# Expert answers weighted at the gate and summed in one DRAM array by accumulating scatters

## The diff under test

The routing weight of each token is put on the expert's gated rows, not on the answers in the last stage: the weights are cut into three bfloat16 parts and go through the same one-hot products that make the token lists, into `wsl`. The scatter adds into `expert_sums`, one row for each token, by a DMA with an accumulating write; that array is zeroed by GpSimd's transfers during the mixer stage. A token's two experts are of one group, and experts are now taken from the four groups in turns, so that they stand at least four apart. The last stage loads one row for each token instead of two, all nine loads ahead, without the weighting and the sum, and is unrolled.

```diff
-    out_dram = nc.dram_tensor("expert_outs", [2 * TOK, D], F32).ap()
+    f_dram = nc.dram_tensor("expert_sums", [TOK, D], F32).ap()
...
+        def expert(s, oct_):
+            return oct_ * (RING // NGR) + ((s % NGR) * EPG + s // NGR)
...
 # SP, last stage
-            def load_y(q, slot, uses, looped):
-                wait(sp, f_made, q - 3)
-                ...
-                sp.dma_start(yg[0:r, slot].rearrange("p k d -> p (k d)"), src).then_inc(Y_IN[slot][0], 16)
-            for q in range(4):
-                load_y(q, q, 0, False)
+            for q in range(NQ):
+                if q == 0:
+                    sp.dma_start(yg[0:NS, 0, :], f_dram[SEQ:TOK, :]).then_inc(F_IN[0][0], 16)
                 else:
+                    sp.dma_start(yg[:, q, :], f_dram[(q - 1) * P:q * P, :]).then_inc(F_IN[q][0], 16)
...
 # GpSimd, mixer stage, in each of eight steps
+                pool.dma_start(f_dram[0:SEQ, :].rearrange("(t h p) d -> t p h d", h=2, p=64)[bass.ds(q, 1)]
+                               .rearrange("t p h d -> (t p) h d"),
+                               zero[64:P, :].unsqueeze(1).to_broadcast([64, 2, D])).then_inc(f_zeroed, 16)
...
 # GpSimd, expert stage
             def answer(n, s):
                 wait_apart(pool, ysb_made, n + 1, pool_passed)
-                pool.indirect_dma_start(out_dram, bass.IndirectOffsetOnAxis(idx[s % IX][:, 1:2], 0),
-                                        ysb[:, s % 2, :], None,
-                                        bounds_check=2 * TOK - 1, oob_is_err=False).then_inc(eo_out[s % 2], 16)
+                pool.indirect_dma_start(f_dram, bass.IndirectOffsetOnAxis(idx[s % IX][:, 0:1], 0),
+                                        ysb[:, s % 2, :], None, bounds_check=TOK - 1, oob_is_err=False,
+                                        compute_op=ALU.add).then_inc(eo_out[s % 2], 16)
...
 # ScalarE, last stage: one pass over the row, no weighting
-                act.activation(f1[0:r, s % 2, :], yg[0:r, s, 0, :], ACT.Copy, scale=wts[0:r, bass.ds(q, 1), 0]
-                               ).then_inc(f1_made, 1)
-                act.activation(fj[0:r, par, :], ff[0:r, par, :], ACT.Square, accum_out=ss[0:r, par:par + 1]
+                act.activation(fj[0:r, q % 2, :], yg[0:r, q, :], ACT.Square, accum_out=fss[0:r, q:q + 1]
                                ).then_inc(sum_made, 1)
...
 # VectorE, routing: three bfloat16 parts of the weights
+                link(dve.tensor_copy(wpart[0][:, :, :], both))
+                link(dve.tensor_tensor(wrest[:, :, :], both, wpart[0][:, :, :], ALU.subtract))
+                link(dve.tensor_copy(wpart[1][:, :, :], wrest[:, :, :]))
+                link(dve.tensor_tensor(wpart[2][:, :, :], wrest[:, :, :], wpart[1][:, :, :], ALU.subtract))
+                spread(1)
+                link(spread(2))
+                spread(0).then_inc(w_mask, 1)
+            def weight_lists():
+                dve.wait_ge(list_mm, len(BATCH) + 1)
+                for out, at in ((wsl, PS[:, 7, 2 * NE:5 * NE]), (none, PS[:, 5, 0:3 * NE])):
+                    x = dve.tensor_reduce(out[:, :], at.rearrange("p (a e) -> p e a", e=NE), AX_X, ALU.add)
+                link(x)
+                link(dve.tensor_tensor(wsl[:, :], wsl[:, :], none[:, :], ALU.add))
...
 # VectorE, expert stage
-                    dve.tensor_tensor(act_rows[:, par, :], PS[:, 2 + par, FE:2 * FE], sil[:, :], ALU.mult
-                                      ).then_inc(act_made, 1)
+                    dve.scalar_tensor_tensor(act_rows[:, par, :], PS[:, 2 + par, FE:2 * FE],
+                                             wsl[:, bass.ds(expert(s, oct_), 1)], sil[:, :], ALU.mult, ALU.mult
+                                             ).then_inc(act_made, 1)
...
 # VectorE, last stage
-                dve.scalar_tensor_tensor(ff[0:r, par, :], yg[0:r, s, 1, :], wts[0:r, bass.ds(q, 1), 1],
-                                         f1[0:r, par, :], ALU.mult, ALU.add).then_inc(f_made, 1)
-                dve.scalar_tensor_tensor(fo[0:r, par, :], ff[0:r, par, :], rstd[0:r, par:par + 1], g2,
-                                         ALU.mult, ALU.mult).then_inc(f_scaled, 1)
+                dve.scalar_tensor_tensor(out, yg[0:r, q, :], frs[0:r, q:q + 1], g2, ALU.mult, ALU.mult
+                                         ).then_inc(f_scaled, 1)
```

More of the change, by code:

```diff
@@ L120, in trunk_step @@
         END = nc.sbuf_usable_end // 32 * 32
-        keep = Place(nc, BASE, BASE + 11264)
+        keep = Place(nc, BASE, BASE + 12288)
         ident = keep("ident", [P, P], F32)
+        vec_at = keep.at
         vecT = keep("vecT", [P, 4 * KD], F32)
+        cT_at = keep.at
         cT = keep("cT", [P, KD, NC], F32)
@@ L134, in trunk_step @@
         A1T = keep("A1T", [P, KD, NC], F32)
+        keep.at += 736
         mod_end = keep.at
@@ L178, in trunk_step @@
         is_row = keep("is_row", [P, 1], F32)
-        lst = keep("lst", [P, NE, 2], U32)
+        lst = keep("lst", [P, NE], U32)
         idx = [keep(f"idx{i}", [P, 2], U32) for i in range(IX)]
@@ L213, in trunk_step @@
         none_u = v("none_u", [P, NQ * NE * 2], U32)
+        wsl = Place(nc, cT_at, c_at)("wsl", [P, NE], F32)
         early = Place(nc, keep.end, lo_at)
@@ L258, in trunk_step @@
         ptail = f("ptail", [P, NG, PST], F32)
+        zero = Place(nc, f.at, END)("zero", [P, D], F32)
         bias = f("bias", [NC, 2, 2 * CH], F32)
@@ L304, in trunk_step @@
         eix = wt("eix", [P, NB, 8], U32)
+        wt = Place(nc, spare_at + 16 * D, big.at)
         oh12 = wt("oh12", [P, NB, 2, 8], F32)
@@ L307, in trunk_step @@
         none = wt("none", [P, NE], F32)
-        wt = Place(nc, c_at, c_end)
+        wt = Place(nc, vec_at, cT_at)
+        wpart = [wt(f"wpart{i}", [P, NB, 2], BF16) for i in range(3)]
+        wrest = wt("wrest", [P, NB, 2], F32)
+        wt = Place(nc, c_at, mod_end)
         m12 = wt("m12", [P, NB, 2, NE], F32)
@@ L311, in trunk_step @@
         oh_pos = wt("oh_pos", [P, NB * 2, P], BF16)
-        rowid = Place(nc, c_end, mod_end)("rowid", [P, NB, 2, 2, NE], BF16)
+        rowid = Place(nc, wt.at, mod_end)("rowid", [P, NB, 2, 5, NE], BF16)
         RING = 8
@@ L344, in trunk_step @@
         e = Place(nc, keep.end, big.at)
-        yg = e("yg", [P, 4, 2, D], F32)
-        f1 = e("f1", [P, 2, D], F32)
-        ff = e("ff", [P, 2, D], F32)
+        yg = e("yg", [P, NQ, D], F32)
         fj = e("fj", [P, 2, D], F32)
-        fo = e("fo", [P, 2, D], F32)
+        FO = 4
+        fo = e("fo", [P, FO, D], F32)
+        e = Place(nc, c_end, mod_end)
+        fss, fms, frs = [e(n, [P, NQ], F32) for n in ("fss", "fms", "frs")]
         PS = ctx.enter_context(nc.psum_tensor("PS", [P, 8, 512], F32))
@@ L422, in trunk_step @@
         o_out = sem("o_out")
-        f1_made = sem("f1_made")
-        f_made = sem("f_made")
+        f_zeroed = sem("f_zeroed")
+        w_mask = sem("w_mask")
         f_scaled = sem("f_scaled")
         fo_made = sem("fo_made")
-        y_out = sems("y_out", 2)
         vec_in = sem("vec_in")
@@ L502, in trunk_step @@
         X_IN = (16 * ((NQ + 1) // 2), 16 * (NQ // 2))
-        Y_IN = ((x_in[0], 2 * X_IN[0]), (x_in[1], 2 * X_IN[1]), (mt_in[0], X_IN[1]), (mt_in[1], X_IN[1]))
+        F_IN = ((x_in[0], 2 * X_IN[0]), (x_in[1], 2 * X_IN[1]), (mt_in[0], X_IN[1]), (mt_in[1], X_IN[1]),
+                (w_in_rows[0], 32), (w_in_rows[1], 32), (w_inn[0], 160), (w_inn[1], 144), (w_inn[2], 144))
+        Y_OUT = tuple((s, 16 * (HD // 2)) for s in vf_in + vfs_in)
+        def expert(s, oct_):
+            return oct_ * (RING // NGR) + ((s % NGR) * EPG + s // NGR)
         THIRD = TOK // 3
@@ L515, in trunk_step @@
         POS_AT, CNT_AT = NB * NL, NB * (NL + NE)
-        NONE_AT = float(2 * P)
+        NONE_AT = float(P)
         ROUTE_STEP = [b[-1] + 3 for b in BATCH]
@@ L707, in w_step, with load_gate_up @@
                     load_x(q + 1, 1 - par, looped)
-            def load_gate_up(n, s):
+            def load_gate_up(n, s, oct_):
                 wait(sp, gu_mm, n - (RING - 1))
-                one = bass.ds(n, 1)
+                one = bass.ds(expert(s, oct_), 1)
                 sp.dma_start(wgu[s][:, 0], w_exp_gate[0, one].rearrange("a (p k) f -> p (a k) f", k=KD)
@@ L716, in load_gate_up, with load_down @@
                              ).then_inc(we_in[s], 16)
-            def load_down(n, s):
+            def load_down(n, s, oct_):
                 wait(sp, down_mm, n - (RING - 1))
-                sp.dma_start(wd[s][:, :], w_exp_down[0, bass.ds(n, 1)].rearrange("a f d -> f (a d)")
+                sp.dma_start(wd[s][:, :], w_exp_down[0, bass.ds(expert(s, oct_), 1)].rearrange("a f d -> f (a d)")
                              ).then_inc(we_in[s], 16)
             def load_expert(n):
-                load_gate_up(n, n)
-                load_down(n, n)
+                load_gate_up(n, n, 0)
+                load_down(n, n, 0)
             load_x(0, 0, False)
@@ L736, in _ @@
                 load_expert(n)
```

(117 more changed lines are left out.)

17 lines of the change are left out of this document (9 added, 8 removed).

## The computation

```python
top_v, top_i = lax.top_k(sel, TOP_K_IN_GROUP)
top_w = jax.nn.softmax(top_v, axis=-1) * p_g
expert_id = g_idx[..., None] * EXPERTS_PER_GROUP + top_i
combine = jnp.sum(jax.nn.one_hot(expert_id, N_EXPERTS) * top_w[..., None], axis=2)
gate = jnp.einsum("btd,edf->btef", h, w_exp_gate)
up = jnp.einsum("btd,edf->btef", h, w_exp_up)
act = jax.nn.silu(gate) * up * combine[..., None]
f = jnp.einsum("btef,efd->btd", act, w_exp_down)
...
x = x + gt2 * rms_norm(f, g_post_ffn)
```

## Where the time went without the edit

| what | before |
|---|---|
| median of 3 runs | 946.92 us |
| the profiled execution: its own time, its span | 950.83 us, 949.2 us |
| mean granted TensorE clock | 0.945 |
| TensorE busy | 844.3 us (89%) |
| VectorE busy | 506.0 us (53%) |
| ScalarE busy | 337.3 us (36%) |
| GpSimd busy | 171.4 us (18%) |
| DMA: bytes, mean rate | 166.10 MB, 175 GB/s |
| queue q0 (GpSimd's own): packets, MB, share of 16 engines | 10656, 21.53 MB, 6.2% |

### Its profile

One profiled execution on the slowest core, in us unless ns is written; L12 is line 12 of the kernel. 1 busy time (PEld: TensorE's weight loads), 2 busy tenths in 40 slices (PEclk: granted clock), 3 DMA queues, 4 the chain that ended last, 5 costly groups with the idle time before them and its releaser, 6 DMA issues. The chain is left out here.

```text
span 949.2 us, 13336 instructions
## 1 busy us (share of the span) xinstructions
PE 844.3 (89%) x5016; PEld 726.9 (77%) x5016; DVE 506.0 (53%) x646; ACT 337.3 (36%) x386; POOL 171.4 (18%) x258
## 2 busy tenths in 40 slices
PE   7999999999999999999999889999449999999500
PEld 3368889999999999999999658888448877787300
DVE  0377785483442515344251565566647666676286
ACT  2343322311331312312131413332236666767352
POOL 2023330000000000000000021100234444453132
PEclk9999999999999999999999999999559999999855
DMA  9802215703544151424315157443669999993284
GB/s 337 318 11 69 88 67 175 226 1 108 174 131 156 52 179 48 155 68 157 128 53 198 35 174 267 133 134 134 258 219 327 348 328 341 332 347 145 76 317 185
DMA packets 111132, 166.10 MB, mean 175 GB/s; under 512 B 11911, under 2 KB 83687, under 8 KB 110039
## 3 DMA queue, kind: packets, MB, share of 16 engines
q1 hardware_dynamic: 96471, 138.64, 42.3%
q0 software_dynamic: 10656, 21.53, 6.2%
q10 hardware_dynamic: 3960, 5.33, 1.7%
HBM read 147.94 MB, written 34.40 MB: 192 GB/s over the span
## 5 line engine op out<-in xcount | busy, mean ns | idle before, releaser
L1905 PE MATMUL PS<-hT_hi,w_hi 128*128 128x344 f32 x672 | 146.7, 327 | 0.0
L1905 PE MATMUL PS<-hT_lo,w_hi 128*128 128x344 f32 x672 | 142.7, 320 | 0.0
L1905 PE MATMUL PS<-hT_hi,w_lo 128*128 128x344 f32 x672 | 141.6, 319 | 0.0
L1905 PEld LDWEIGHTS PS<-hT_hi,w_hi 128*128 128x128 f32 x672 | 112.4, 188 | 3.4 <-issue 3.4
L1905 PEld LDWEIGHTS PS<-hT_lo,w_hi 128*128 128x128 f32 x672 | 113.6, 189 | 0.0
L1905 PEld LDWEIGHTS PS<-hT_hi,w_lo 128*128 128x128 f32 x672 | 111.9, 188 | 0.0
L1393 DVE TENSOR_TENSOR w_lo<-wraw,w_hi 128x1024 fp32r<-128x1024 f32 x28 | 34.2, 1221 | 85.0 <-ACT w_hi L1065 84.8
L2123 PE MATMUL PS<-wgu_hi,hgT_hi 128*128 128x256 f32 x256 | 75.9, 297 | 0.0
L1747 DVE TENSOR_TENSOR wgu_lo<-wgu,wgu_hi 128x2048 fp32r<-128x2048 f32 x32 | 73.3, 2290 | 0.8 <-ACT wgu_hi L1224 0.8
L2123 PE MATMUL PS<-wgu_hi,hgT_lo 128*128 128x256 f32 x256 | 73.2, 286 | 0.0
L2123 PE MATMUL PS<-wgu_lo,hgT_hi 128*128 128x256 f32 x256 | 73.1, 285 | 0.0
(11 more groups left out here) (249 smaller groups left out, 1477.7 us busy)
## 6 DMA issues: line engine op xcount, KB each, us to landing
ada_raw<-in_w_ada_dram SPq DMA_DIRECT2D x16, 1024.0 KB, 7.0
wgu<-in_w_exp_gate_dram SPq DMA_DIRECT2D x32, 512.0 KB, 5.4
wgu<-in_w_exp_up_dram SPq DMA_DIRECT2D x32, 512.0 KB, 12.0
wd<-in_w_exp_down_dram SPq DMA_DIRECT2D x32, 512.0 KB, 15.3
wraw<-in_w_in_dram SPq DMA_DIRECT2D x28, 512.0 KB, 6.8
adaV<-in_w_ada_dram SPq DMA_DIRECT2D x8, 1024.0 KB, 10.1
yg<-expert_outs SPq DMA_DIRECT2D x8, 1024.0 KB, 6.5
merged<-mg POOLq DMA_DIRECT2D x8, 516.0 KB, 3.0
```

Source lines behind the costliest of these rows:

```text
L1905: mm = pe.matmul(PS[:, REGION[region] + t, 0:THIRD], a[hslot][:, k, :], b[:, k, t * THIRD:(t + 1) * THIRD], start=(k == 0 and j == 0), sto ...
```

## Timing with the edit

New time over old: 1.0209, so slower.

| what | before | after |
|---|---|---|
| median | 948.49 us (4 runs) | 968.36 us (4 runs, 964.5 to 970.5) |
| ratio to before, 95% interval | | 1.0209 (1.0182 to 1.0236) |
| span of the profiled execution | 949.2 us | 965.5 us |
| start of the first answer's copy (`ysb`) | 716.0 us | 718.0 us |
| from there to the start of the last answer's copy | 175.8 us | 202.8 us |

The three differences, +2.0, +27.0 and -12.7 us, make the 16.3 us between the two spans. (The median before is of four runs here; the prediction started from three, 946.92 us.) The rows on the first and the last answer's copy rest on these lines, before and after: ScalarE's 32 copies of answers, with the start of the first and of the last.

The account below looks back on a forecast made before the run. TensorE and the scatters' round were taken to limit the expert stage almost equally, row loads and vector and scalar passes the last stage. 946.9 - 18 + 10 + 1 = 940, then 937 us as TensorE hides part; range 926 to 966.

Parts of the forecast that it names:

- The addend is read beside weight loads that fill the engines: Expert stage: an accumulating scatter must read the row it adds to before writing, beside weight loads already filling the DMA engines.
- the ring of eight weight buffers runs ahead and can give way: Expert stage: the weights' ring runs ahead and can yield to the scatters' extra reads; no time was added for it.
- after 850 us the DMA share is only 0.35: Late expert stage: DMA share is only 0.35 after 850 us, so bandwidth alone is not exceeded by much.
- The scatter's time stands in the round of two answer buffers: Expert stage: a buffer is free only once its scatter has landed, so longer scatters add about 10 us in all.
- 1 us for each of eleven pairs of experts: Expert stage: 1 us more on each scatter for some eleven pairs, about 10 us all told.
- TensorE would hide a part: Expert stage: part of the longer scatter is hidden by TensorE's own limit, taking the sum from 940 to 937 us.
- The last stage shrinks by 18 us: Last stage: nine loads half as large, issued at once, and two vector passes a tile; about 30 us against 47.9.
- the vector passes' 2.53 us: Last stage: VectorE keeps two passes a tile, 1.30 + 1.23 = 2.53 us, 22.8 us for nine tiles.
- Routing 1 us, zeroing 0: Routing's small VectorE operations, mostly under the first gather, cost 1 us; zeroing lies where DMA has room, 0.
- The strongest way to the other side: Expert stage: scatter 13 us instead of 8.7, eleven pairs cost 44 us, end near 972; chance of slower overall 0.25.

## Looking back

### Why the prediction was wrong

The forecast was 937 us, 926 to 966, most likely faster; the kernel took 968.36 us and is 2.1% slower. **The main cause is that the accumulating scatters hold up the loads of expert weights in the DMA engines, which these loads already filled, so that the weights came late.** With the accumulate alone taken off, all else of the change kept, the kernel took 938.78 us, and the expert stage, from the start of the first answer's copy to that of the last, was 27.8 us shorter (175.0 us, against 202.8). An accumulating packet of 4,096 bytes takes 327 ns of an engine, a plain one 159.

The forecast's points, one by one:

- *The addend is read beside weight loads that fill the engines; but the ring of eight weight buffers runs ahead and can give way, after 850 us the DMA share is only 0.35, so bandwidth alone is not exceeded by much: nothing in the sum.* This is the step that failed. The ring had nothing to give. In the kernel before, the ninth expert's weights landed at 721.9 us and were first used at 742.2, a lead of 20 us; the lead then shrank expert by expert, and the 31st expert's weights landed at 871.0 us and were used at 871.1. The lines of these two experts are below: from the timeline the issue of the down load, the last of an expert's three, and ScalarE's first use of the weights; then the load's us from issue to landing, last in its line. And 0.35 was no room for weights, as the last load was issued at 850.0 us.

```profile
715.92 0.33 SPq L721 DMA_DIRECT2D wd<-in_w_exp_down_dram  x1
742.17 1.90 ACT L1224 ACTIVATE wgu_hi<-wgu 128x2048 fp32r<-128x2048 f32 x1
wd<-in_w_exp_down_dram SPq DMA_DIRECT2D x1, 512.0 KB, 6.0
...
845.88 3.59 SPq L721 DMA_DIRECT2D wd<-in_w_exp_down_dram  x1
871.06 1.90 ACT L1224 ACTIVATE wgu_hi<-wgu 128x2048 fp32r<-128x2048 f32 x1
wd<-in_w_exp_down_dram SPq DMA_DIRECT2D x1, 512.0 KB, 25.1
```

So whatever slows the loads lengthens the stage. Between these two experts the weights came every 6.78 us before, every 6.75 us with the plain scatter, and every 8.04 us in the kernel after: 22 times 1.26 is 27.7 us, and the stage grew by 27.0, as both kernels begin with some 20 us of lead and end with none. After the change the lead was used up at the 17th expert, and from 802 us on ScalarE waited 44.7 us for weights in 14 pieces, which before it never did.

With the down weights of experts 8 to 31 not loaded (12.6 MB less) the stage fell from 202.8 to 184.8 us, the accumulate kept.

- *The scatter's time stands in the round of two answer buffers (a buffer is free only once its scatter has landed), about 10 us in all.* The mechanism was right, but it did not set the time. Without those down loads the stage was 9.8 us over that of the plain scatter, and four answer buffers in place of two took that away (172.4 us). That 10 and 9.8 agree is in part luck: the forecast had 1 us for each of eleven pairs of experts, one round compared took 12.92 us for 11.69, and GpSimd's issue of a scatter, 1.60 us for 1.01, was in no term. With all weights loaded it was hidden: four buffers alone left the stage at 203.4 us and the kernel at 968.90 us. The two limits do not add; the longer one shows. The forecast took 3 us off because TensorE would hide a part; late weights hid it.
- *The last stage shrinks by 18 us.* It shrank by 16.3 us, from 47.9 to 31.6 us between the last scatter's landing and the end of the last vector instruction. (The last scatter itself took 6.08 us for 3.21, in no term of the forecast.) The tile's time is not the vector passes' 2.53 us but 2.98 (948.87 to 951.85): GpSimd's two instructions for the root, on one column, take 1.28 + 1.53 us there, while VectorE's passes run; against 0.20 + 0.56 us for the same two lines earlier in the kernel, with VectorE idle. The lines below, from the kernel after, show first those earlier two (start, us, engine, line), then the last stage, where each ends with the VectorE instruction beside it or up to 0.4 us later.

```profile
667.22 0.20 POOL ms L847
667.50 0.56 POOL rs L849
...
948.87 1.28 DVE L1818 SCALAR_TENSOR_TENSOR fo<-yg,frs,G2b 128x1024 f32<-128x1024 f32 x1 [0.44 <-POOL frs L849]
948.91 1.28 POOL L847 TENSOR_SCALAR fms<-fss 128x1 f32<-128x1 f32 x1
950.18 1.23 DVE L1821 TENSOR_TENSOR fo<-fo,x 128x1024 f32<-128x1024 f32 x1
950.28 1.53 POOL L849 TENSOR_TENSOR frs<-fms,mhalf 128x1 f32<-128x1 f32 x1
```

- *Routing 1 us, zeroing 0.* The first answer's copy started 2.0 us later, at 718.0 us. In the six changes of the new kernel, whose routing and zeroing are the same, it started at 719.2 to 721.4 us, against 716.0 in the one profiled execution before: so the cost is probably above 1 us, 2 to 5 us, and no more can be read from single executions.
- *The strongest way to the other side* was a scatter of 13 us for 8.7 under load, ending near 972 us. The time came close to that by luck and not by that way: the scatter's median landing under load was 9.5 us for 8.4.

The Trainium skill states in DMA: Bandwidth & Descriptors, Rules for kernel authors, that an accumulate reads its destination and writes it later. The traces agree: against the plain scatter, GpSimd's queue took 10.6% of the engines' time for 8.3% at the same 11,840 packets, and the shortest landing was 6.0 us for 3.1. The Trainium skill states in the GPSIMD Engine Reference, Specifications, that GpSimd's interfaces to SBUF are shared with VectorE, with contention when VectorE has two inputs in SBUF. The two root instructions agree with that, 1.28 and 1.53 us beside such passes for 0.20 and 0.56 us alone; no run here took the passes away.

Left open: why the weights were slowed by 1.26 us an expert when the accumulate's own engine time, 24.4 us over 32 experts, is 0.76. The rest goes with a lower mean share: 0.90 to 0.92 from 800 to 850 us, while weights were waited for, where the kernel before reached 0.95 and 0.98. With each accumulating scatter replaced by two plain ones, which took nearly as much engine time (100.0 us of GpSimd's queue for 102.3), weights came every 7.3 us and nobody waited for them. Whether single engines were loaded unevenly or stood still within the accumulates was not tried. Nor was the order of the experts run by itself; the plain scatter keeps the new order, at the old stage length.

### What to carry to other kernels

Price an accumulating write at no less than twice its bytes of engine time, and put it where the engines have room; here, beside a stream of weights that filled them, a saving of 16 us in the last stage was paid with 27 us in the stage before it. To judge a prefetch ring, read its lead, the time from an expert's weights landing to their first use, along the stage: here it fell from 20 us to nothing in the kernel before the change, without one wait to show it, and a share of 0.35 after the last load was no reserve. And before adding buffers to a wait, lift the suspected limits singly and together; here buffers alone gave nothing, less traffic alone took 18.0 us off the stage, and both 30.4 us.

### What the runs showed of the hardware

- An accumulating packet of 4,096 bytes took 327 ns of a DMA engine, a plain one 159 ns; in all, 32 scatters of 8.5 MB took 24.4 us more of the sixteen engines, and a second plain scatter of the same rows took 22.1 us more.
- The counted bytes of an accumulating DMA leave out what it reads of its destination: 25.77 MB on GpSimd's queue with the accumulate, 25.76 MB without, at 102.3 and 77.9 us of the engines. Its sign here was a falling GB/s at a nearly unchanged share (328 and 0.93 before, 283 and 0.90 after).
- With the weight loads over, the last accumulating scatter landed in 6.08 us and the last plain one in 3.21; over all 32 the medians were 9.4 and 8.3 us, a smaller gap. The lines below are with the accumulate, then with the plain scatter. GpSimd's issue of one took 1.60 us (median), of a plain one 1.01.

```profile
DMA to landing us min/median/max: 6.0/9.4/11.3
```

```profile
DMA to landing us min/median/max: 3.1/8.3/10.3
```

- Of GpSimd's two one-column instructions, one took over six times as long beside VectorE's wide passes (1.28 us for 0.20), the other 2.7 times (1.53 for 0.56), and in the last stage that set the time of a tile.
